# Loading x and the first weight tile by halves of the channel blocks, behind a shorter warm-up

### What is the reference?

```python
def mixer_layer(h, buf_a, buf_b, norm_g, w_in, conv_a_w, conv_a_b, ln_a_g, ln_a_b, conv_b_w, w_pa, w_pb, w_out):
    z = rmsnorm(h, norm_g)                                  # (tokens, 1024)
    proj = jnp.einsum('btd,de->bte', z, w_in)               # 9 x 1024 columns
    a_val, a_glu, a_gate, b_h, b_c, b_b, b_gate, m_a, m_b = jnp.split(proj, SPLIT_IDX, axis=-1)
    u_a = a_val * jax.nn.sigmoid(a_glu)
    c_a, new_buf_a = causal_dwconv(buf_a, u_a, conv_a_w)    # 31 taps
    c_a = layernorm(c_a + conv_a_b, ln_a_g, ln_a_b)
    y_a = jax.nn.silu(c_a) * jax.nn.silu(a_gate)
    u_b = b_c * b_h
    c_b, new_buf_b = causal_dwconv(buf_b, u_b, conv_b_w)    # 3 taps
    y_b = b_b * c_b * jax.nn.silu(b_gate)
    merged = (jax.nn.sigmoid(m_a) * jnp.einsum('btc,cd->btd', y_a, w_pa)
              + jax.nn.sigmoid(m_b) * jnp.einsum('btc,cd->btd', y_b, w_pb))
    return h + jnp.einsum('btd,de->bte', merged, w_out), new_buf_a, new_buf_b
```

### What was edited?

The load of x and that of the first tile's weights are each cut into two loads, of channel blocks 0 to 3 and 4 to 7, and issued in turn: x, weights, x, weights. Each of the four has its own semaphore, and the squares, xg and the first tile's products wait for the half they read. The warm-up runs 8 products in the split format instead of 14. The other three tiles of the first chunk are loaded as before.

```diff
-WARM, WARM_SPLIT = 8, 14
+WARM, WARM_SPLIT = 8, 8
...
-            sp.dma_start(x[:, :, :], x_t).then_inc(x_in, 16)
-            for q in range(PER):
-                sp.dma_start(plain(0, q), w_first[q]).then_inc(first_in[q], 16)
+            for h_ in range(2):
+                js = slice(KH * h_, KH * (h_ + 1))
+                sp.dma_start(x[:, js, :], x_t[:, js, :]).then_inc(x_in[h_], 16)
+                sp.dma_start(plain(0, 0)[:, js, :], w_first[0][:, js, :]).then_inc(tile0_in[h_], 16)
+            for q in range(1, PER):
+                sp.dma_start(plain(0, q), w_first[q]).then_inc(first_in[q - 1], 16)
...
-                act.wait_ge(x_in, 16)
+                act.wait_ge(x_in[h_], 16)
...
-                dve.wait_ge(x_in, 16)
+                dve.wait_ge(x_in[h_], 16)
...
                 if c == 0:
-                    pe.wait_ge(first_in[q], 16)
+                    if q:
+                        pe.wait_ge(first_in[q - 1], 16)
...
                     if t in (0, PER) and k % KH == 0:
+                        if t == 0:
+                            pe.wait_ge(tile0_in[k // KH], 16)
                         pe.wait_ge(z_ready if t else xg_ready, k // KH + 1)
```

More of the change, by code:

```diff
@@ L136, in program @@
         conv_sum = ctx.enter_context(nc.psum_tensor("conv_sum", [P, K * OWN], F32))
-        x_in, cst_in, past_in = sem("x_in"), sem("cst_in"), sem("past_in")
-        first_in = [sem(f"first_in{q}") for q in range(PER)]
+        x_in, tile0_in = [sem(f"x_in{i}") for i in range(2)], [sem(f"tile0_in{i}") for i in range(2)]
+        cst_in, past_in = sem("cst_in"), sem("past_in")
+        first_in = [sem(f"first_in{q}") for q in range(1, PER)]
         w_loaded = [sem(f"w_loaded{s}") for s in range(2 * SLOTS)]
```

### Where does the old version spend its time?

How to read it: one execution, slowest core, us unless ns; L and a number is a source line. 1 busy time by engine, 2 the same in 40 slices (tenths; PEclk the granted TensorE clock), 3 DMA queues, 4 the chain that set the end, 5 groups by cost and what they waited for, 6 DMA issues and landing times.

```text
span 188.1 us, 3603 instructions; the slowest of 8 cores (184.1 to 188.1 us)
## 1 busy us (share of the span) xinstructions
PE 180.6 (96%) x1354; PEld 174.2 (93%) x1354; DVE 137.3 (73%) x346; ACT 83.9 (45%) x200; POOL 88.6 (47%) x67
## 2 busy tenths in 40 slices
PE   7899999999999999999999999999999999999970
PEld 7899999999999999999999999899899898998850
DVE  0435379848999999996735996599957655789952
ACT  3203202493796477210123877586254814803142
POOL 5000000265077287030110298897960995995930
PEclk9999999999999999999999999999999999999996
DMA  4999999999999999999999998999999999910003
GB/s 139 258 321 314 326 343 347 333 345 338 338 338 343 338 331 345 333 301 366 340 321 286 308 289 254 298 314 303 348 322 336 314 349 321 375 56 0 3 0 112
DMA packets 8513, 53.35 MB, mean 284 GB/s; under 512 B 1072, under 2 KB 1328, under 8 KB 2608
## 3 DMA queue, kind: packets, MB, share of 16 engines
q1 hardware_dynamic: 8208, 52.59, 85.1%
q10 hardware_dynamic: 288, 0.52, 0.7%
HBM read 52.32 MB, written 0.79 MB: 282 GB/s over the span
## 4 chain that ended last, share of the span: by engine, by line
PE 92%; DMA 4%; DVE 1%; ACT 1%; issue 0%; SPq 0%
PE bank L781 73%; PE bank L798 18%; DMA ring<-w_first 4%; PE conv_sum L821 0%; PE stat L811 0%; ACT sq L448 0%; PE stat L764 0%; DVE z L551 0%; SPq L231 0%; ACT root_h L450 0%; DVE y_s L756 0%; DVE rinv_h L748 0%; DVE rinv_s L753 0%; DVE z L750 0%
## 5 line engine op out<-in xcount | busy, mean ns | idle before, releaser
L781 PE MATMUL bank<-z,ring 128*128 128x129 f32 (+2 forms) x960 | 112.9, 279 | 0.0
L781 PEld LDWEIGHTS bank<-z,ring 128*128 128x128 f32 x960 | 112.3, 190 | 0.0
L286 POOL TENSOR_TENSOR w_low<-ring,w_high 128x1024 fp32r<-128x1024 f32 x24 | 58.2, 2458 | 23.0 <-ACT w_high L350 23.0
L497 DVE SCALAR_TENSOR_TENSOR conv_sum<-ua,cst,conv_sum 128x128 f32<-128x128 f32 x160 | 42.8, 347 | 0.0
L297 POOL TENSOR_TENSOR tap_sum<-tap_sum,gate_a 128x512 f32<-128x512 f32 x10 | 12.1, 1207 | 41.5 <-ACT gate_a L380 40.6
L350 ACT ACTIVATE w_high<-ring 128x1024 fp32r<-128x1024 f32 x24 | 24.2, 1052 | 6.7 <-DMA ring<-w_halves 5.4
L781 PE MATMUL bank<-gate_b,ring 128*128 128x129 f32 x128 | 14.9, 274 | 0.0
L781 PEld LDWEIGHTS bank<-gate_b,ring 128*128 128x128 f32 x128 | 14.8, 191 | 0.2
L297 POOL TENSOR_TENSOR tap_sum<-tap_sum,sq 128x512 f32<-128x512 f32 x8 | 10.7, 1341 | 6.1 <-ACT sq L380 5.6
L380 ACT ACTIVATE gate_a<-ua,cst 128x128 f32<-128x128 f32 x40 | 13.1, 391 | 0.3 <-POOL tap_sum L297 0.2
L798 PE MATMUL bank<-w_high,st_z 128*128 128x512 f32 x32 | 12.9, 403 | 0.0
(11 more groups left out here) (127 smaller groups left out, 193.1 us busy)
## 6 DMA issues: line engine op xcount, KB each, us to landing
ring<-w_halves SPq DMA_DIRECT2D x46, 1024.0 KB, 10.2
ring<-w_first SPq DMA_DIRECT2D x4, 512.0 KB, 9.0
x<-x_t SPq DMA_DIRECT2D x1, 640.0 KB, 6.4
bh<-tail_in SPq DMA_DIRECT2D x1, 512.0 KB, 7.5
ub<-tail_in SPq DMA_DIRECT2D x1, 512.0 KB, 8.4
state_t<-state ACTq DMA_DIRECT2D x1, 256.0 KB, 8.6
y_t<-z ACTq DMA_DIRECT2D x1, 256.0 KB, 2.6
y_t<-z SPq DMA_DIRECT2D x1, 256.0 KB, 2.8
```

What stands on the lines that cost most here:

```text
L286: G.tensor_tensor(w_low[:, n % PARTS, :, :], raw(n), w_high[:, n % PARTS, :, :].bitcast(F32), ALU.subtract)\
L497: V.scalar_tensor_tensor(out=out, in0=u, scalar=const(j, C_WA + i), in1=acc, op0=ALU.mult, op1=ALU.add).then_inc(conv_step, 1)
L781: last = T.matmul(psum(t), plain(c, q)[:, k, :], src[:, k, src.shape[2] - width(t):], start=(k == 0), stop=(k == K - 1))
```

### How fast was the old version?

| what | value |
|---|---|
| median of three runs | 190.26 us (190.17 to 190.79) |
| profiled execution, its own time | 190.08 us |
| span of its slowest core (7) | 188.1 us (all cores: 184.1 to 188.1) |
| TensorE busy, core 7 | 180.6 us, 96% |
| chain of waits, core 7 | PE 92%, DMA 4%, DVE 1%, ACT 1% |
| TensorE's wait for the first tile's weights, cores 1, 2, 3, 5, 6, 7 | 1.5, 0.9, 1.7, 1.8, 0.6, 0.6 us; none on cores 0 and 4 |
| DMA, core 7 | 53.35 MB, mean 284 GB/s |

### What happened to the run time?

The edit saved 0.55% of the run time.

The change takes 0.9945 of the time before, with a 95% interval of 0.9923 to 0.9968: about 1.05 us less of 190.42 us. The medians over all 16 executions of each are 189.79 and 190.42 us. The ratio counts fast executions alone: it leaves out two of the kernel before, at 213.32 and 220.58 us, and five of the change, at 191.11 to 192.08 us, over 1.5% above its fastest. With them counted, the change's mean is 190.14 us, against 190.46 us for the other 14 before: 0.32 us less, with a 95% interval of some 0.6 us to either side. So the gain is clear in eleven executions of sixteen and isn't shown over all of them.

A forecast was written before the change was run, and what follows sets the result against it. TensorE was taken as the bound, 92% of the chain of waits, behind a front waiting for loads, with the slowest core setting the time: 190.3 - 1.1 = 189.2 us, between 187.5 and 190.8, with 0.68 for faster.

The forecast's parts named there:

- the sum's one term: At the first tile: eight products of its first half won at their fast price, 8 x 0.144 = 1.1 us.
- The first half of the tile starts near 6.4 us: First tile: needing 576 KB instead of 1152 KB, halves land near 5.5 us; 0.8 us for half of xg follows.
- The second half of its weights lands about when the whole did: First tile's loads: eight products at 227 ns fill 6.4 to 8.2 us, then the second half of the weights is there.
- Eight instructions done early win 1.1 us: Slowest core's first tile: only these are won if the rate rises when it did; at the slow rate, 1.8 us.
- a gain of perhaps 0.5 us: On cores already fast: the second tile's weights land next and leave perhaps this much of the early start.
- The rate rises when it did: TensorE in the first tiles: its rate rises at the same time as before, so 1.1 us is won, not 1.8.
- the 227 ns of the sum: Slow-rate price of each product in core 7's first two tiles, used for the first half's eight products.
- The shorter warm-up isn't in the way: Ahead of the first tile: six products fewer at 231 ns end the warm-up at 6.33 us, before the 6.4 us start.
- The rival: First tiles: shorter warm-up and hole between halves idle TensorE on more cores, slowing products; 191.2 us, chance 0.16 for slower.

### Why was the prediction right in its number, and wrong in its mechanism?

The measured time fell by 0.55%, some 1.05 us; 189.2 us had been predicted, from a gain of 1.1 us (8 x 0.144, which is 1.15). That the number came out is luck: the sum's one term, eight instructions (four products) done early, stood for something else. And the 0.55% is that of eleven executions; over all sixteen, five of them at 191.1 to 192.1 us, the mean is 0.3 us less than before, with an interval of 0.6 us to either side, so over all of them not even the sign is shown.

**The main cause.** Where the change is faster, it is because fewer cores run the first two tiles at TensorE's lower rate, and the slowest core sets the time. In the profile before, four cores of eight needed 6.0 to 7.3 us for the 32 instructions of these tiles, where the others needed 4.6 to 4.7; after the change two cores ran slowly, and only in the second tile, 4.0 and 4.1 us instead of 2.4. The median slowest span fell from 188.3 to 187.4 us (187.7 over all 16 executions). The proof is a run whose first tile again waited for all of its weights, so that nothing was done early, and whose warm-up ended in ten more products of constants: it took 0.9943 of the time before, the same as the change. Without those ten products the same kernel took 1.0026, with seven of eight cores at the slow rate. The whole loads of before, with eight products of constants in float32 at the end of the shorter warm-up, gave 0.9915 with no slow core.

Cores came to the slow rate in two ways. On cores 3 and 5 before, TensorE had been idle for 1.7 and 1.8 us, and the granted clock fell to about 0.50 at some 8 to 9 us; on cores 0 and 7 the rate had not risen yet, with no idle time and 0.6 us of it ahead of the first tile, and rose at some 10 and 14 us. One core of each kind, before:

```profile
core 0 of [0, 1, 2, 3, 4, 5, 6, 7], span 186.4 us
...
7.51 6.05 PE L781 MATMUL bank<-xg,ring 128*128 128x159 f32 x32
...
core 5 of [0, 1, 2, 3, 4, 5, 6, 7], span 186.9 us
...
8.17 6.23 PE L781 MATMUL bank<-xg,ring 128*128 128x159 f32 x32 [1.83 <-DMA ring<-w_first]
```

Point by point:

- *The first half of the tile starts near 6.4 us, since it needs half the bytes.* Right, and a little earlier: 5.4 to 6.2 us.
- *The second half of its weights lands about when the whole did.* Wrong. The second half of the tile started at 8.0 to 9.4 us, 8.75 on average over the cores; the whole tile had started at 6.8 to 8.7 us, 7.8 on average. From 2 to 11 us a core's DMA moved 252 GB/s on average after the change, 275 before (the mean of the eight cores' one-microsecond windows in each profile). Which part of the change costs that, the smaller pieces, the order, or the later issue of the loads behind, wasn't tried apart.
- *Eight instructions done early win 1.1 us.* This step failed. On a core that was at the fast rate they win nothing, since the next weights come later too: the second tile started near 9.1 to 9.6 us on the three fastest cores before, and at 9.9 to 11.8 us after. The fastest core's span rose from 184.2 to 185.2 us, where a gain of perhaps 0.5 us had been named. What paid was that they kept TensorE at work ahead of the wait: with the first tile held back until all its weights were there the kernel took 1.0026 instead of 0.9945, and ten products of constants ahead of it gave 0.9943.
- *The rate rises when it did.* Wrong, and it is the step that hid the mechanism. All cores ran the first half of the tile in 1.3 to 1.7 us, where eight instructions at the 227 ns of the sum take 1.8 us, and the second half in 1.3 to 1.4 us where it is listed apart; before, core 7 had run 5 to 6 instructions a microsecond from 9 to 14 us, and 9 or 10 after that. Part of this is the execution and not the change: on core 7 the rate was up by the end of the warm-up, whose eight split products took 1.09 us there and 1.95 us on cores 0, 2, 5 and 6.
- *The shorter warm-up isn't in the way.* Not quite: on seven of eight cores the profile shows no wait between it and the first half of the tile; only core 4 waited, 0.43 us, for the weights. By itself it pays nothing: alone it took 0.9993 of the time before. With the longer warm-up the halves took 0.9967, but 0.9990 by the means of all executions under 200 us; whether the warm-up's length matters beside the halves stays open.
- *The rival: holes drop the clock on more cores, 191.2 us.* The mechanism is real. In the profiled execution the balance was the other way: slow cores were fewer than before, not more. There cores 3 and 4 lost the clock after holes of 2.4 and 1.5 us and a second one of 0.9 to 1.0 us; five products of constants in the first of these holes brought the kernel to 0.9911 of the time before. In the five executions of 191.1 to 192.1 us the time is the rival's: their slowest cores took 189.0 to 190.0 us, at a mean granted clock of 0.970 to 0.979, where the profiled core 3 had 188.3 us and 0.984. No trace of them was kept, so where the clock fell in them isn't shown.

The Trainium skill, in "TensorE: Matmul & The Clock Gate", section "What's actually happening", says that "the default state is throttled, and activity releases the throttle". The runs agree: a granted clock of 0.50 after 3.39 us of idle time, and with products of constants ahead of the first tile all eight cores ran it at the fast rate; on cores 0 and 7 before, though, the warm-up of 14 split products had not yet brought the fast rate. The same page, under "HAM oscillation — how this bites in real kernels", describes waits for loads that bring the lower clock back tile after tile; here it bites once, in front, and in the profile before it makes the first two tiles of a slow core 1.4 to 2.7 us longer.

### What carries over to other kernels?

When all cores run the same program and the slowest sets the time, look at all of their fronts before summing one: here the spans before differed by 4.0 us, and so did the ends of the first two tiles (11.4 us on core 6, 15.4 us on core 7). What a warm-up has to reach is the high rate at the first tile: of the cores before, one with no idle time was slow there (6.05 us for two tiles) and one with 1.50 us of it was fast (4.62 us). Time the warm-up against the latest core's load, and fill later holes too, before cutting loads smaller: the longer warm-up in float32 gave 0.9915 with the loads left whole. An early start that the next load gives back at once may still pay, but for the engine's rate and not for the work it moved.

### What did the hardware show that was not expected?

The granted clock in the records can read 1.00 while TensorE runs at the lower rate. Core 0 of the kernel whose first tile waits for both halves of its weights ran 5 to 6 instructions a microsecond, against 9 to 10 at the fast rate, all under 1.00 (window, length, PE busy and instructions, granted clock, DMA share, GB/s):

```profile
9.00:10.00 1.00, 1.00 (x5) 1.00 0.97 287
10.00:11.00 1.00, 1.00 (x5) 1.00 1.17 348
11.00:12.00 1.00, 1.00 (x6) 1.00 0.91 262
```

So the rate was counted here from the length of the instructions, and the granted clock taken as a witness only where it fell.

The fourteen split products of the warm-up before did not bring every core to the high rate: on cores 0 and 7 all of them ran at 231 ns (3.23 us), and the first tile began slowly straight behind them or after 0.59 us. With float32 products at the end instead, no core was slow when the first tile came. Whether the kind of product or only its later end does that wasn't tried.
